# First layer of a two-layer block: the recurrence inside the query/key/value product, the gates' product inside the attention, and three projections in one phase

## Chip, cores, metric

One core of one Trainium2 chip runs the whole program. The metric is the device time of one execution in microseconds, and the verdict is the ratio of the changed kernel's time to that of the kernel before.

## What is computed

Batch 1, 512 tokens, width 1024, float32. The change lies in the mixing part of the first of two layers. The second layer (sparse attention, forgetting attention, 32 experts of which 4 are taken) follows it and is not touched.

```python
h = rmsnorm(x, norm_mix_g)
q, k, v, xr, gr, g_attn, g_rnn = split(h @ w_in)          # seven products of 1024 x 1024
# differential attention, 8 heads of 2 x 64, causal, with a bias by distance
logits = einsum('bqhcd,bkhcd->bhcqk', rmsnorm(q), rmsnorm(k)) * scale + bias
p = softmax(logits); attn = p[:, :, 0] - lam * p[:, :, 1]
attn_out = rmsnorm(einsum('bhqk,bkhe->bqhe', attn, v), subln_g)
# recurrence, per channel over time
xc = conv4(xr); r = sigmoid(xc @ w_a + b_a); i = sigmoid(xc @ w_x + b_x)   # 8 blocks of 128 x 128
a = exp(-8 r softplus(-lru_lambda)); b = sqrt(-expm1(2 log a)) * i * xc
rnn_out = scan(h_t = a_t h_{t-1} + b_t) * gelu(gr)
merged = sigmoid(g_attn) * (attn_out @ w_proj_attn) + sigmoid(g_rnn) * (rnn_out @ w_proj_rnn)
x = x + merged @ w_out
```

## The kernel before

Every large product runs in a split form: a weight block of 1024 x 512 comes by DMA into one of two slots of `weight_ring`. ScalarE copies each half of it (128 x 2048) to a rounded `split_high` (L169), VectorE subtracts to get `split_low` (L172), and TensorE makes three products for each pair of tiles (high x high, high x low, low x high). A half of a block is 48 matmuls of 128 x 128 by 512 columns; two halves make a block and fill four PSUM banks, and this text calls the work on one half a window. `Gemm.phase` runs blocks in pairs; within it each engine has its own stream of instructions and waits on semaphores. A phase is a `Block`: all engines meet at its end, so whatever runs after it waits for its slowest engine.

The mixing part is a row of such blocks, one after the other:

- `gemm.phase(2, recurrent, ...)` makes `xr` and `gr` (384 matmuls) into `XG`.
- `lru(...)` (L386 to L474): the convolution on VectorE (L411, L415), 16 plain f32 products with the gate weights `lru_wa` and `lru_wx` (L446, L448), sigmoids, exponentials, tanh and root on ScalarE (L459 to L473), and the scans (L435) and products on VectorE. Tiles are whole: [128, 8, 512].
- `gemm.phase(3, ...)` makes `QKV` (576 matmuls).
- `diff_attention(...)`: squares and sums of q and k over all of it (L666, L508), then a loop over the heads. On TensorE a head holds the scores of four query blocks q and two halves c (L586 with 64 rows, the bias by L590 through an identity), the transposes of the combined probabilities (L603), the transposes of the next head's q and k (L622) and the products with the values (L611). ScalarE does the exponentials (L676) and moves the transposes (L683, L692), VectorE the maxima (L522), the combination of two softmaxes (L529 to L534), the stores (L540) and the scaling of q and k (L546). PSUM banks 0 to 3 hold scores, 4 and 5 transposes, 6 and 7 outputs.
- The norm of the attention's output and `transpose_rows` (L1906 to L351).
- `gemm.phase(3, ...)`: the two gates (384 matmuls) and the attention's projection (192).
- `split_cols(rnn)`, a phase of 192 matmuls with `w_proj_rnn`, `split_cols(merge)`, and a phase of 192 with `w_out` whose results VectorE adds to `x_rows` (L1877).

## Time and profile before

| | us |
|---|---|
| median of three runs | 3523.51 |
| lowest, highest | 3509.86, 3536.86 |
| span of the profiled execution, first to last instruction | 3512.7 |
| its mixing part of the first layer | 47.07 to 880.35 |

The time of a run holds the span and what lies around it. For the profiled execution itself no other time than its span is given, so every sum is made on the span and then carried to the median by their distance, 10.8 us. A wait on one engine is a loss only where the stage's last engine waits with it; the granted clock of TensorE is 1.0 at 2.4 GHz and 0.5 at 1.2 GHz.

### The profile page before, as it was taken

Reading aid. Unit: us, or ns where it says so; the run is one execution under the profiler, and the core shown is the slowest. Engines: PE = TensorE matmul, PEld = TensorE weight load, DVE = VectorE, ACT = ScalarE, POOL = GpSimd, SP = SyncE. Lnnn points to the kernel's source line nnn. Section 1 sums busy time; section 2 is a strip of 40 time slices with the busy share of each in tenths; the row PEclk is TensorE's granted clock in tenths of the full one; section 3 lists DMA queues with packets and bytes.
Section 4 is the critical chain, followed back from the end, with each engine's and each line's share of the span. In section 5 each row is a group of like instructions: output and inputs, shape, how many; then the busy total and the mean of one; then the engine's idle time right before and its main releaser. Section 6 shows DMA issues by size and latency. Waiting matters only on the chain. (4 is left out here: it accounts for less than half of the span.)

```text
span 3512.7 us, 40204 instructions
## 1 busy us (share of the span) xinstructions
PE 3022.6 (86%) x12711; PEld 2354.4 (67%) x12711; DVE 1960.7 (56%) x2163; ACT 1615.2 (46%) x1820; POOL 130.6 (4%) x137
## 2 busy tenths in 40 slices
PE   6759687988789889699977399999999999999947
PEld 5548344777678768578766377777777777777725
DVE  2442443223323332333344389889898888898853
ACT  2322322321322222233352277777777777777722
POOL 0000000000000000000000200000000000000010
PEclk9979665999999999655587599999999999999968
DMA  4112000222222222300011399999999999999970
GB/s 152 60 48 96 0 0 0 72 96 72 72 76 100 88 72 61 50 1 0 0 49 40 116 357 340 359 362 349 346 361 358 341 354 353 355 343 359 357 283 24
DMA packets 282912, 607.94 MB, mean 173 GB/s; under 512 B 22391, under 2 KB 47625, under 8 KB 282778
## 3 DMA queue, kind: packets, MB, share of 16 engines
q1 hardware_dynamic: 266778, 554.53, 43.2%
q0 software_dynamic: 9152, 27.30, 2.3%
q10 hardware_dynamic: 6912, 25.17, 1.8%
q8 instruction: 45, 0.74, 0.1%
q14 instruction: 25, 0.20, 0.0%
HBM read 575.54 MB, written 31.36 MB: 173 GB/s over the span
## 5 line engine op out<-in xcount | busy, mean ns | idle before, releaser
L1415 PE MATMUL bank<-unit_high,hT_high 128*128 128x512 f32 x1680 | 681.3, 406 | 49.7 <-DVE hT_low L1497 42.8
L1486 DVE TENSOR_TENSOR unit_low<-weight_ring,unit_high 128x2048 fp32r<-128x2048 f32 x280 | 632.2, 2288 | 137.8 <-ACT unit_high L1532 137.8
L1417 PE MATMUL bank<-unit_high,hT_low 128*128 128x512 f32 x1680 | 666.6, 397 | 0.0
L1416 PE MATMUL bank<-unit_low,hT_high 128*128 128x512 f32 x1680 | 666.2, 397 | 0.0
L172 DVE TENSOR_TENSOR split_low<-weight_ring,split_high 128x2048 fp32r<-128x2048 f32 (+1 forms) x92 | 208.1, 2270 | 674.7 <-ACT split_high L169 674.7
L1532 ACT ACTIVATE unit_high<-weight_ring 128x2048 fp32r<-128x2048 f32 x280 | 520.4, 1907 | 89.5 <-DMA weight_ring<-in_w_up 79.5
L169 ACT ACTIVATE split_high<-weight_ring 128x2048 fp32r<-128x2048 f32 (+1 forms) x92 | 173.7, 1897 | 709.9 <-PE bank L152 678.7
L1415 PEld LDWEIGHTS bank<-unit_high,hT_high 128*128 128x128 f32 x1680 | 316.5, 188 | 160.7 <-DVE unit_low L1486 61.1
L1417 PEld LDWEIGHTS bank<-unit_high,hT_low 128*128 128x128 f32 x1680 | 317.0, 189 | 77.1
L1416 PEld LDWEIGHTS bank<-unit_low,hT_high 128*128 128x128 f32 x1680 | 317.3, 189 | 70.4
L1486 DVE TENSOR_TENSOR unit_low<-raw_units,unit_high 128x2048 fp32r<-128x2048 f32 x140 | 317.3, 2287 | 2.0 <-ACT unit_high L1532 1.3
L152 PE MATMUL bank<-hT_high,split_high 128*128 128x512 f32 x640 | 255.2, 399 | 27.4 <-DVE split_low L172 27.4
L1532 ACT ACTIVATE unit_high<-raw_units 128x2048 fp32r<-128x2048 f32 x140 | 262.8, 1910 | 27.1 <-ACT expert_rows L1553 21.4
L152 PE MATMUL bank<-hT_low,split_high 128*128 128x512 f32 x640 | 254.3, 397 | 0.0
L152 PE MATMUL bank<-hT_high,split_low 128*128 128x512 f32 x640 | 254.0, 397 | 0.0
L152 PE MATMUL bank<-split_high,hT_high 128*128 128x512 f32 (+1 forms) x384 | 150.6, 392 | 57.3 <-DVE split_low L172 57.3
L152 PEld LDWEIGHTS bank<-hT_high,split_high 128*128 128x128 f32 x640 | 122.7, 192 | 55.5 <-DVE split_low L172 28.3
L152 PE MATMUL bank<-split_high,hT_low 128*128 128x512 f32 (+1 forms) x384 | 149.9, 390 | 0.0
L152 PE MATMUL bank<-split_low,hT_high 128*128 128x512 f32 (+1 forms) x384 | 149.7, 390 | 0.0
L152 PEld LDWEIGHTS bank<-hT_low,split_high 128*128 128x128 f32 x640 | 122.6, 192 | 27.4
L152 PEld LDWEIGHTS bank<-hT_high,split_low 128*128 128x128 f32 x640 | 122.5, 191 | 27.3
L152 PEld LDWEIGHTS bank<-split_high,hT_high 128*128 128x128 f32 x384 | 73.8, 192 | 74.2 <-DVE split_low L172 58.7
(398 smaller groups left out, 4180.2 us busy)
## 6 DMA issues: line engine op xcount, KB each, us to landing
weight_ring<-in_w_up SPq DMA_DIRECT2D x420, 512.0 KB, 7.6
raw_units<-in_w_up SPq DMA_DIRECT2D x140, 512.0 KB, 9.2
weight_ring<-in_w_down SPq DMA_DIRECT2D x140, 512.0 KB, 9.9
raw_units<-in_w_down SPq DMA_DIRECT2D x140, 512.0 KB, 10.3
weight_ring<-in_w_in SPq DMA_DIRECT2D x36, 1024.0 KB, 7.2
expert_out<-expert_rows ACTq DMA_DIRECT2D x36, 512.0 KB, 6.7
weight_ring<-in_w_up SPq DMA_DIRECT2D x16, 1024.0 KB, 6.3
weight_ring<-in_w_down SPq DMA_DIRECT2D x16, 1024.0 KB, 6.3
```

The costliest lines, as they stand in the source:

```text
L152: mm = pe.matmul(self.bank[4 * b + j][:, 0:width], lhsT, rhs, start=start and k == 0 and n == 0, stop=stop and k == 7 and n == 2)
L169: eng.activation(self.high[:, h, :, 0:width], raw, ACT.Copy).then_inc(self.high_ready, 1)
L172: eng.tensor_tensor(self.low[:, h, :, 0:width], raw, self.high[:, h, :, 0:width].bitcast(F32), ALU.subtract)\
L1415: pe.matmul(bk, h[:, k, :], wh, start=first, stop=False)
L1416: pe.matmul(bk, h[:, k, :], wl, start=False, stop=False)
L1417: return pe.matmul(bk, l[:, k, :], wh, start=False, stop=last)
L1486: dve.tensor_tensor(ul[:, u % SPLIT, :], raw[u % RAW], uh[:, u % SPLIT, :].bitcast(F32), ALU.subtract)\
L1532: act.activation(uh[:, u % SPLIT, :], raw[r], ACT.Copy).then_inc(s["high_ready"], 1)
```

## The change

`lru`, `diff_attention`, `transpose_rows` and `split_cols` go. In their place stand three blocks.

`qkv_with_recurrence` runs the six blocks (12 windows) of the query/key/value product, and works through the recurrence in four groups of two channel tiles between the windows. Window w mod 3 decides which part of a group stands there. The products rotate over banks 0 to 5 and are all drained by ScalarE; banks 6 and 7 take the gate products. The squares and sums of q and k stand in windows 4 and 10, four pieces each through one buffer. `gelu(gr)` is applied where ScalarE drains it in the phase ahead. Tile shapes in the recurrence shrink from 128 x 4096 to 128 x 1024.

`attention_with_gates` holds the eight heads written out, with one bank for transposes, one for outputs, and two for the gates' product, whose 384 matmuls stand in pieces of 3 to 5 between the steps of the attention (`fill`). Its weight blocks are split in 16 pieces of 128 x 1024. The scaling of q and k is no longer in the heads. The bias is read at the start of this block and no longer in the norm ahead of the first product.

`projections` runs six blocks (12 windows): two with `w_proj_rnn`, two with `w_proj_attn`, two with `w_out`. The norm of the attention's output, its 32 transposes, the gates' sigmoids and the merge stand between the windows. `x` is read again from memory for the last sum, since its tile holds other data meanwhile.

```diff
+def qkv_with_recurrence(nc, sem, bank, ring, hT, vecT, XR, G, Q, K, V, w_in, w_a_dram, w_x_dram, weights_in, then):
...
+                def gate_products(t):
+                    pe.wait_ge(s["convolved"], t + 1)
+                    if t:
+                        pe.wait_ge(s["gate_ready"], 2 * t)
+                    for m, w in enumerate((wa, wx)):
+                        pe.matmul(bank[6 + m][:, :], w[:, t, :], xc[:, t % PAIR, :], start=True, stop=True)\
+                          .then_inc(s["gate_product"], 1)
+                pe.wait_ge(s["gate_w"], 32)
+                for w in range(WINDOWS):
+                    n, h = divmod(w, 2)
+                    pe.wait_ge(s["w_low_ready"], w + 1)
+                    for j in range(4):
+                        p = 4 * n + j
+                        if h == 0 and p >= BANKS:
+                            pe.wait_ge(s["drained"], p - BANKS + 1)
+                        for k in range(4 * h, 4 * h + 4):
+                            for m, (wp, xp) in enumerate(((0, 0), (0, 1), (1, 0))):
+                                mm = pe.matmul(bank[p % BANKS][:, :], hT[xp][:, k, j * P:(j + 1) * P], (high, low)[wp][:, h, k % 4, :],
+                                               start=k == 0 and m == 0, stop=k == 7 and m == 2)
+                        if h == 1:
+                            mm.then_inc(s["product"], 1)
+                        if w % 3 == 1 and j == 2:
+                            gate_products(PAIR * (w // 3) + 1)
+                    if h == 0:
+                        mm.then_inc(s["half_used"], 1)
+                    if w % 3 == 0:
+                        gate_products(PAIR * (w // 3))
...
+                def squares(m):
+                    act.wait_ge(s["drained"], 8 * (m + 1))
+                    for t in range(TT):
+                        act.wait_ge(s["summed"], TT * m + t)
+                        act.activation(sq[:, :], rows[m][:, t, :], ACT.Square).then_inc(s["squared"], 1)
...
+                for w in range(WINDOWS):
+                    if 1 <= w < WINDOWS - 1:
+                        split_high(w + 1)
+                    if w and w % 2 == 0:
+                        drain(w // 2 - 1)
+                    if w == 0:
+                        act.wait_ge(s["abs"], 1)
+                        act.activation(sp_t[:, 1, :], sp_t[:, 0, :], ACT.Exp).then_inc(s["exp"], 1)
+                    if w % 3 == 1:
+                        gates(w // 3)
+                        decays(w // 3)
+                    if w in (4, 10):
+                        squares(w // 6)
+                    if w % 3 == 2:
+                        root(w // 3)
+                    if w in (5, 11):
+                        norm_root(w // 6)
...
+                for w in range(WINDOWS):
+                    if 1 <= w < WINDOWS - 1:
+                        split_low(w + 1)
+                    if w % 3 == 0:
+                        if w:
+                            gated_output(w // 3 - 1)
+                        convolve(w // 3)
+                    if w == 0:
+                        softplus()
+                    if w % 3 == 1:
+                        gate_input(w // 3)
+                    if w in (4, 10):
+                        sums(w // 6)
+                    if w % 3 == 2:
+                        scaled_input(w // 3)
+                    if w == 7:
...
+def attention_with_gates(nc, sem, bank, ring, ident, hT, vecT, Q, K, V, GA, flat_bias, neg_lam, w_in, gates_at, weights_in, then):
...
+                def fill(count):
+                    for _ in range(min(count, TILES * 24 - filled[0])):
+                        t, m = divmod(filled[0], 24)
+                        k, part = divmod(m, 3)
+                        if m == 0:
+                            pe.wait_ge(s["w_low_ready"], t + 1)
+                            if t >= 2:
+                                pe.wait_ge(s["tile_drained"], t - 1)
+                        wp, xp = ((0, 0), (0, 1), (1, 0))[part]
+                        mm = pe.matmul(GB[t % 2][:, :], (high, low)[wp][:, t % SLOTS, k, :], hT[xp][:, k, :],
+                                       start=m == 0, stop=m == 23)
+                        if m == 23:
+                            mm.then_inc(s["tile_product"], 1)
...
+                for h in range(HEADS):
+                    last = h + 1 == HEADS
+                    turn(h, 0)
+                    fill(3)
+                    scores(h, 2)
+                    fill(3)
+                    values(h, 0)
+                    fill(3)
+                    turn(h, 1)
+                    fill(3)
+                    scores(h, 3)
+                    fill(3)
+                    if not last:
+                        turn_qk(h + 1, 0)
+                        fill(3)
+                    values(h, 1)
+                    fill(3)
+                    if not last:
+                        turn_qk(h + 1, 1)
+                        fill(5)
+                    turn(h, 2)
+                    fill(4)
+                    if not last:
+                        scores(h + 1, 0)
+                        fill(4)
+                    values(h, 2)
+                    fill(4)
+                    turn(h, 3)
+                    fill(4)
+                    if not last:
+                        scores(h + 1, 1)
+                        fill(3)
+                    values(h, 3)
+                    fill(3)
...
+def projections(nc, sem, bank, ring, ident, hT, vecT, A, x, GA, G, O, K, weights_in, then):
...
+                for w in range(WINDOWS):
+                    n, h = divmod(w, 2)
+                    pe.wait_ge(s["w_low_ready"], w + 1)
+                    src, ready = ((rT, "rnn_low"), (hT, "turn_low"), (rT, "merge_low"))[n // 2]
+                    for j in range(4):
+                        p = 4 * n + j
...
+                                    lhsT, rhs = src[xp][:, k, j * P:(j + 1) * P], wt
+                                mm = pe.matmul(bank[p % BANKS][:, :], lhsT, rhs, start=k == 0 and m == 0, stop=k == 7 and m == 2)
+                        if h == 1:
+                            mm.then_inc(s["product"], 1)
+                        if w in (2, 3):
+                            turn(4 * (w - 2) + j)
...
-            gemm.phase(1, block_pieces(ring, A["w_out"][0]), rows_of(mixT), None, residual,
-                       following=block_pieces(ring, A["w_up"][0]))
+            V = st.enter_context(nc.sbuf_tensor("values", [P, TT, D], F32))
+            gates_at = QKW + 2 * D
+            qkv_with_recurrence(nc, sem, bank, ring, hT, vecT, by_channel, G, Q, K, V, w_in, A["w_rg_a"][0], A["w_rg_x"][0],
+                                qkv_in, first_blocks(w_in, gates_at, gates_in))
+            attention_with_gates(nc, sem, bank, ring, ident, hT, vecT, Q, K, V, by_channel, flat, neg_lam, w_in, gates_at, gates_in,
+                                 first_blocks(A["w_proj_rnn"][0], 0, proj_in))
+        projections(nc, sem, bank, ring, ident, hT, vecT, A, x, by_channel, G, Q, K, proj_in,
+                    lambda sp: gemm.load_ahead(sp, block_pieces(ring, A["w_up"][0])))
+        gemm.ahead = True
```

In the product of queries, keys and values, ScalarE had the drain of a block (`QKV`, L1875) and the next halves' high parts (L169) in a loop, and register instructions:

```order
L1875 ISA
L1875 ACTIVATE QKV<-bank 128x512
L75 REGISTER_ALU
L1875 ISA
L1875 ACTIVATE QKV<-bank 128x512
L189 REGISTER_ALU
L189 COMPARE_AND_BRANCH
L169 ACTIVATE split_high<-weight_ring 128x2048 x2
L1875 ACTIVATE QKV<-bank 128x512 x4
```

Now, around windows 4 to 6, the same engine has this between the drain and the next high part (`qkv_w_high`; `x_rows` holds the recurrence's `a` here):

```order
L422 ACTIVATE qkv_i<-bank,vecT 128x512
L429 ACT_TABLE_LOAD
L429 ACTIVATE x_rows<-qkv_r,qkv_softplus 128x512 x2
L432 ACTIVATE qkv_r<-qkv_r,qkv_softplus 128x512 x2
L443 ACTIVATE qkv_squares<-queries 128x1024 x4
L408 ACTIVATE qkv_w_high<-weight_ring 128x2048
L437 ACT_TABLE_LOAD
L437 ACTIVATE qkv_r<-qkv_r 128x1024
L447 ACTIVATE qkv_rstd<-qkv_stat 128x64
L408 ACTIVATE qkv_w_high<-weight_ring 128x2048
L413 ACTIVATE keys<-bank 128x512 x4
```

The sigmoids, exponentials, tanh and the four squares now stand ahead of the high half of window 6, which a window's matmuls wait for.

In the attention TensorE had in a head (transposes of `da_comb`, scores from `da_qkT` and `biasE`, products with `QKV`):

```order
L603 MATMUL bank<-ident,da_comb 128x128 x4
L75 REGISTER_ALU
L586 MATMUL bank<-da_qkT 128x256
L590 ISA
L590 MATMUL bank<-biasE,ident 128x256
L75 REGISTER_ALU
L586 MATMUL bank<-da_qkT 128x256
L590 MATMUL bank<-biasE,ident 128x256
L611 MATMUL bank<-QKV,da_turned 128x128 x3
L611 ISA
L611 MATMUL bank<-QKV,da_turned 128x128
```

and now, between the values of one query block and the scores of a later one:

```order
L662 MATMUL bank<-values,da_turned 128x128
L615 MATMUL bank<-hT_low,da_w_high 128x512
L615 MATMUL bank<-hT_high,da_w_low 128x512
L615 MATMUL bank<-hT_high,da_w_high 128x512
L644 MATMUL bank<-ident,da_comb 128x128 x2
L615 MATMUL bank<-hT_low,da_w_high 128x512
L615 MATMUL bank<-hT_high,da_w_low 128x512
L615 MATMUL bank<-hT_high,da_w_high 128x512
L628 MATMUL bank<-da_qkT 128x512
L631 MATMUL bank<-da_bias,ident 128x256
L628 MATMUL bank<-da_qkT 128x512
```

Three matmuls of the gates' product (`da_w_high`, `da_w_low` against `hT`) now stand between any two steps of the attention, and the register and semaphore instructions of the loop are gone.

## Rows read from the trace of the kernel before

**Rows 1.** Stages: window, length, busy PE PEld DVE ACT POOL, PEclk, DMA share, GB/s

```profile
47.07:139.65 92.58, 92.57 (x384) 74.10 (x384) 20.19 (x14) 15.64 (x14) 0.00 (x0) 0.97 0.26 91
139.65:218.50 78.85, 17.20 (x33) 6.12 (x33) 61.01 (x75) 38.58 (x42) 0.00 (x0) 0.69 0.05 14
218.50:355.90 137.40, 137.03 (x576) 109.66 (x576) 32.08 (x23) 25.23 (x22) 0.00 (x0) 0.98 0.26 92
355.90:600.84 244.94, 194.59 (x560) 111.99 (x560) 97.22 (x245) 70.93 (x180) 0.00 (x0) 0.63 0.00 0
600.84:628.10 27.26, 5.61 (x32) 5.40 (x32) 17.30 (x15) 13.97 (x13) 0.00 (x0) 0.63 0.00 0
628.10:765.90 137.80, 135.72 (x576) 109.88 (x576) 30.62 (x21) 29.36 (x29) 0.00 (x0) 0.98 0.26 92
765.90:880.35 114.45, 92.23 (x384) 75.28 (x384) 43.51 (x48) 22.66 (x23) 0.00 (x0) 0.88 0.21 74
```

**Rows 2.** Two heads of the attention, the same columns

```profile
427.40:451.40 24.00, 20.51 (x72) 12.39 (x71) 10.84 (x31) 7.77 (x23) 0.00 (x0) 0.78 0.00 0
531.90:561.70 29.80, 26.45 (x72) 14.95 (x71) 10.85 (x30) 7.70 (x23) 0.00 (x0) 0.56 0.00 0
```

**Rows 3.** Timeline of VectorE in the recurrence: start us, duration us, instruction

```profile
159.03 2.32 DVE L415 SCALAR_TENSOR_TENSOR lru_xc<-XG,vecT,lru_xc 128x511 f32<-128x511 f32 x3
...
181.22 4.42 DVE L425 TENSOR_TENSOR lru_xc<-XG 128x4096 f32<-128x4096 f32 x1 [5.68 <-ACT XG L466]
...
198.84 10.03 DVE L435 TENSOR_TENSOR_SCAN lru_xc<-XG,lru_i 128x512 f32<-128x512 f32 x8
```

**Rows 4.** Timeline of ScalarE in the recurrence

```profile
173.18 0.69 ACT L459 ACTIVATE lru_r<-bank,vecT 128x512 f32<-128x512 f32 x1 [1.99 <-PE bank L446]
...
176.12 5.00 ACT L466 ACTIVATE XG<-lru_r,lru_softplus 128x512 f32<-128x512 f32 x8
...
186.19 1.28 ACT L473 ACT_TABLE_LOAD   x1
190.74 3.62 ACT L473 ACTIVATE lru_r<-lru_r 128x4096 f32<-128x4096 f32 x1 [3.27 <-DVE lru_r L428]
```

**Rows 5.** The gate weights' transfers: KB and us from issue to landing

```profile
lru_wx<-in_w_rg_x SPq DMA_DIRECT2D x1, 512.0 KB, 6.3
```

**Rows 6.** Timeline of TensorE: products with the gate weights

```profile
152.20 1.02 PE L446 MATMUL bank<-lru_xc,lru_wa 128*128 128x512 f32 x2
153.06 1.02 PE L448 MATMUL bank<-lru_xc,lru_wx 128*128 128x512 f32 x2
```

**Rows 7.** Timeline of VectorE in the output projection

```profile
848.73 2.29 DVE L172 TENSOR_TENSOR split_low<-weight_ring,split_high 128x2048 fp32r<-128x2048 f32 x1 [13.36 <-ACT split_high L169]
859.62 2.29 DVE L172 TENSOR_TENSOR split_low<-weight_ring,split_high 128x2048 fp32r<-128x2048 f32 x1 [8.59 <-ACT split_high L169]
```

**Rows 8.** The page's fifth part: the high half of a weight block

```profile
L169 ACT ACTIVATE split_high<-weight_ring 128x2048 fp32r<-128x2048 f32 (+1 forms) x92 | 173.7, 1897 | 709.9 <-PE bank L152 678.7
```

**Rows 9.** Timeline of TensorE in one head of the attention

```profile
429.27 0.48 PE L586 MATMUL bank<-da_qkT 64*128 64x128 f32 x2
...
430.88 0.91 PE L611 MATMUL bank<-QKV,da_turned 128*128 x6
433.29 0.66 PE L603 MATMUL bank<-ident,da_comb 128*128 128x128 f32 x4 [1.50 <-DVE da_comb L534]
...
439.42 0.91 PE L586 MATMUL bank<-da_qkT 64*128 64x384 f32 x2
...
440.89 0.91 PE L586 MATMUL bank<-da_qkT 64*128 64x384 f32 x2
```

**Rows 10.** Start of the last head's steps on TensorE

```profile
576.66 0.48 PE L603 MATMUL bank<-ident,da_comb 128*128 128x128 f32 x1
```

**Rows 11.** Last store of the attention on VectorE

```profile
600.55 0.29 DVE L540 COPY diff_out<-bank 128x128 f32<-128x128 f32 x1 [3.32 <-PE bank L611]
```

880 lines of the change are left out of this document (505 added, 375 removed).

## The prediction, made before the changed kernel was run

> **What bounds the kernel now.** I read the table of stages first. It splits the mixing part of the first layer (47.07 to 880.35, 833 us of the 3512.7 us span) by what TensorE does [rows 1]. Three rows are dense: 384 matmuls in 92.58 us, 576 in 137.40, and 576 in 137.80. The first two give the price of one split matmul: (137.40 - 92.58) / (576 - 384) = 0.233 us, and 3.0 us are left over per phase for its slow start. Four rows are not dense. The recurrence takes 78.85 us in which TensorE is busy for 17.20 and VectorE for 61.01. The attention takes 244.94 us with VectorE busy 97.22 and ScalarE 70.93. The norm and the transposes take 27.26 us with TensorE busy 5.61. In the last row 384 matmuls lie in 114.45 us, where 89.6 would do. The second view is two heads of the attention [rows 2]: 24.0 and 29.8 us, with a granted clock of 0.78 and 0.56. Neither TensorE nor any other engine is full there; the head is a chain from scores to maximum to exponential to combination to transpose to values. So the mixing part is a line of stages that each have one long pole, and TensorE is the engine that could be full in all of them. Everything after 880.35 is untouched, and I cost it at zero change: it begins with a norm whose input is ready at one time, in both kernels.
>
> **Part 1: the recurrence beside the QKV product.** Ahead of it nothing changes: 139.65 stays. The GELU goes from a 128x4096 pass to eight drains; ScalarE was busy 15.64 of 92.58 us [rows 1], so it hides there. The bias read that leaves the norm was not what the first product waited for (it waited for its first low half), so it brings nothing.
>
> What moves is VectorE and ScalarE work. Durations: three taps of one channel tile take 2.32 us and, with the scale ahead of them, 2.9; a 128x4096 product 4.42, so a 128x1024 one 1.1; eight scans 10.03, so 1.25 each [rows 3]. On ScalarE a sigmoid is 0.69, an exponential or tanh 5.00 / 8 = 0.63, a table load 1.28, and a 128x4096 pass 3.62, so a 128x1024 one 0.92 [rows 4]. Per group of two channel tiles and three windows VectorE has two convolutions (5.8), five 128x1024 products (5.5), two scans (2.5) and three low halves (6.9): 20.7 us, against three windows of 11.2. It fits, so in sum it is hidden. ScalarE has more table loads (three per group, 15 us over the phase) and fits too.
>
> The block starts TensorE only when both gate weights have landed, 6.3 us after issue [rows 5], while the first halves would be split 2 us earlier. I take 139.65 + 1.2 to the issue + 6.3 = 147.2. From there TensorE has 576 x 0.233 = 134.4, the slow start 3.0, and 16 gate products whose starts are 0.86 us apart [rows 6], 13.8. These are new on the path, since they stand in the dense stream.
>
> Then waits. Queues are in order, so I followed window 4, where ScalarE's squares of q stand ahead of the high half of window 6. From the start of window 4: 36 matmuls 8.4, two gate products 1.8, a sigmoid and a hop 0.9, a table load 1.3, two exponentials and two tanh 2.5: 14.9. Four times square, hop, sum, hop (0.92 + 1.1 + 0.33 = 2.35) without the last sum ends at 23.1. The high half of window 6 (1.90 on average [rows 8]) and the low half (2.29 [rows 7]) follow, 27.5 with hops. Window 6 would begin at 2 x 11.2 + 1.8 = 24.2: TensorE waits 3.3 us. Two smaller ones follow from the same delay (a drain that block 3 needs for its bank, 0.7; the convolution ahead of the gate product of window 6, 1.5): 5.5 in all. Bounds: 0, if the sums and squares overlap more than I think, to 4 x 5.5 = 22, if each group loses this. What is queued behind the squares is the drain of the previous block too, and TensorE needs its banks only two tiles later, which is inside those numbers.
>
> TensorE ends at 147.2 + 134.4 + 3.0 + 13.8 + 5.5 = 303.9. The last group does not end with it. From the start of window 10, squares and sums end at 24.3, then two products, the root, a product, two scans, the gated output, a reciprocal and four 128x1024 scalings of k: 13.2 us more, 37.5. TensorE is done at 24.2. Tail 13.3, so the block ends at 317.2 where it ended at 355.9. Saved: 38.7 us, and with it the attention's own squares, sums and scaling, which are now here.
>
> **Part 2: the gates inside the attention.** Costs of TensorE's own steps at the full clock [rows 9]. One half c of the scores with 128 columns each for score and bias takes (430.88 - 429.27) / 2 = 0.80, one with 384 and 256 takes 440.89 - 439.42 = 1.47: 0.175 per 128 columns, which puts the four query blocks at 0.80, 1.25, 1.47, 1.70 and all eight at 10.4. Six records of the values product take 0.91, 20 take 3.0. Four transposes take 0.66, the 18 of a head 3.0. Together 16.4 us. A head holds 48 gate matmuls, 11.2. Sum 27.6. The fill goes where TensorE waited, so what counts is whether the chain still keeps up. I laid the three streams of one head side by side in their order. Four places come late: the second transpose by 0.4 (behind the maxima of block 2), the third by 0.9 (VectorE holds a low piece of 1.15, which waits for its high piece on ScalarE, before that combination), the last values by 0.2, the next head's first by 0.1. For going from one kind of matmul to the other 28 times I add 0.4. Head: 29.6. Bounds: 27.6 without any wait; upwards the clock decides, see the rivals.
>
> The busy column says otherwise: 20.51 us of TensorE in the head at 0.78 [rows 2], where I count 16.4. Taken as demand it would make the head 20.5 + 11.2 = 31.7 before waits, 29 us more over seven heads, 3390. The Trainium skill ("Perfetto Trace Analysis", Identifying the Most-Contended Engine) holds matmul busy time for a bad measure of how full TensorE is, because matmuls are pipelined, and asks for the busy time of weight loads beside it. The trace agrees: weight loads fill 12.39 of the 24.0 us [rows 2], and in a dense phase 384 matmuls read as 92.57 busy though the next starts each 0.233 us [rows 1]. So I keep the distances between starts.
>
> The start of the block needs 40 gate matmuls (9.3), a slow start (3), the turns of q and k (1.3), two scores (4.1) and the chain to the first combination (about 4): 21.6. Seven heads are 207.2. The last head has 8 fills and then waits as before: it took from 576.66 [rows 10] to 600.84 [rows 11] = 24.2, and I take 22 (16 to 26). Sum 250.8. With 1.1 us between blocks, 317.2 + 1.1 + 250.8 = 569.1. Against 244.94 for the attention and 89.6 of the 137.80 that followed, this is the largest term: it saves 83.7, and 20 of it is the squares and scaling that Part 1 carries.
>
> **Part 3: the projections.** Another 1.1. Then copies of the recurrence's output and a high and a low half before the first matmul, 6.5; slow start 3.0; 12 windows. Here I take the 10.89 us between two low halves [rows 7], 0.227 per matmul, 130.7 (at 0.233: 134.4). 32 transposes at 0.165 in the stream 5.3. The norm (about 20 us on ScalarE and VectorE) lies beside windows 0 and 1, 22 us plus the start; it is needed in window 2, so it is covered. Merging beside windows 6 to 9 fits to within a microsecond: 1.5. The last sum 0.9. It is 147.9, ending at 718.1. Before, the same work filled 600.84 to 880.35 less 89.6 for the gates, 189.9: saved 42.
>
> **The sum.** 880.35 - 718.1 = 162.2 us. 3512.7 - 162.2 = 3350.5 on the span, and 10.8 more on the median of the runs, 3361.
>
> **Rivals.**
>
> A. *TensorE's clock in the attention.* The two heads had 0.78 and 0.56 although TensorE's rows fill 85% and 89% of them [rows 2]. So a fuller stream need not be granted the full clock. Against it: the first had waits of up to 1.5 us [rows 9], which the fill closes, and the dense phases have 0.97 and 0.98 [rows 1]. If heads get 0.78: 27.6 / 0.78 + 1.6 = 37.0, seven cost 52 more, 3413. If 0.56: 27.6 / 0.56 + 1.6 = 50.9, 149 more, 3510, no change.
>
> B. *ScalarE's queue in the QKV product.* If the waits of window 4 hit each group and the tail grows, the block gains nothing over 137.40 + 78.85: 38.7 us back, 3400. For it: the order is fixed and one late table load moves everything. Against: only windows 4 and 10 hold squares.
>
> C. *Slower.* The fill does not cover but adds: in-order TensorE lets the chain wait for gate matmuls at the half clock. A head is then the 29.8 of before [rows 2] plus 48 x 0.467 = 22.4 plus the pieces put into the other queues (two drains 1.4, two high 1.9, two low 2.3): 57.8. Seven cost 197 more than forecast, 3558. It turns slower from a head of 29.6 + 162 / 7 = 52.8 us.
>
> D. *Better than forecast.* No waits in any block, head 27.6, last head 16: 28 us less, 3333.
>
> **How the numbers follow.** Forecast 3361 with its own spread from D's end to 3395 (upper bound of the waits of Part 1, 16, and of Part 2, a microsecond or two per head): 0.72. A at 0.78: 0.12; A at 0.56: 0.03; B 0.09; C 0.04. The runs of before spread over 0.8%, so a change under 1% (3488 to 3559) can't be told from none. Faster 0.93, same 0.03, slower 0.04. The range runs from D's end to a little over A at 0.78: 3335 to 3425.
>
> **What would show it.** Right: the QKV block near 178 us with a wait of TensorE at window 6 for the low half and a tail of VectorE near 13; heads near 29.6 us at a clock near 1.0 with TensorE above 90% busy; the projections near 148. Wrong: a granted clock below 0.9 in the heads; waits at more windows than 6; waits of TensorE for VectorE's combination of over 1 us per step.

## The result and the profile after

The changed kernel takes 3340.1 us (median of four runs, 3336.1 to 3342.9) against 3520.1 us (3509.9 to 3536.9) for the kernel before in the same session: ratio 0.9474, 95% interval 0.9441 to 0.9507. The forecast was 3361 us. The profiled execution took 3339.42 us with a span of 3337.8 us; the clock over all of it is 0.899.

The first view is the table of stages of the changed kernel: the QKV product with the recurrence, the attention with the gates, the projections, and the rest of the program. The columns are the length of the stretch, then busy time and number of records of each engine, the granted clock, the DMA share and GB/s. It answers to [rows 1].

```profile
139.73:316.64 176.91, 152.59 (x608) 116.79 (x609) 105.95 (x112) 85.05 (x96) 0.00 (x0) 0.94 0.23 78
316.64:549.14 232.50, 217.00 (x944) 140.50 (x944) 94.50 (x240) 87.05 (x209) 0.00 (x0) 0.98 0.12 41
549.14:695.42 146.28, 138.35 (x608) 112.85 (x608) 73.04 (x78) 52.15 (x52) 0.00 (x0) 0.96 0.29 101
695.42:3337.80 2642.38, 2336.95 (x10118) 1856.88 (x10118) 1643.88 (x1697) 1379.28 (x1468) 129.96 (x131) 0.88 0.57 210
```

On the page of the profile the row of the granted clock, in 40 slices of 83 us, is

```profile
PEclk9998999989999895555875999999999999999968
```

The attention lies in the fourth to seventh slice, and none of them is under 8. The mixing part ended at 880.35 and now ends at 695.42: 184.9 us. But the span fell by only 174.9. The last row took 2632.35 us before, on the same instructions. Step by step against the forecast:

| | forecast | measured | difference |
|---|---|---|---|
| QKV stage ends (measured: the next block's first instruction) | 317.2 | 316.6 | -0.6 |
| attention stage | 251.9 | 232.5 | -19.4 |
| projections and the step to the next norm | 149.0 | 146.3 | -2.7 |
| everything behind | 2632.4 | 2642.4 | +10.0 |
| span | 3350.5 | 3337.8 | -12.7 |
| from the span to the median of the runs | 10.8 | 2.3 | -8.5 |

The second view is a middle head and the last head of the attention, in the same columns. It answers to [rows 2] and [rows 10, 11].

```profile
365.06:393.20 28.14, 26.69 (x119) 17.19 (x118) 11.76 (x30) 10.72 (x27) 0.00 (x0) 1.00 0.22 75
532.11:548.35 16.24, 12.54 (x53) 6.87 (x51) 7.28 (x20) 5.13 (x13) 0.00 (x0) 1.00 0.01 1
```

ScalarE moves the first transposed ("turned") block of each head out of PSUM at 336.89, 365.06, 393.19, 421.46, 449.63, 477.79, 505.50 and 532.11: five heads of 28.13 to 28.27 us, one of 27.71, and one of 26.61. Before, [rows 2] had 24.00 us at a clock of 0.78 and 29.80 at 0.56, without a gate matmul in them. Now 48 stand in each and the clock is 1.00.

The third view is what TensorE waited for in the QKV stage (line, releaser: us in total, times, longest).

```profile
PE bank L653 <- PEq L92: 14.8, 1, 14.8
PE bank L389 <- DMA qkv_gate_wx<-in_w_rg_x: 7.0, 1, 7.0
PE bank L389 <- DVE qkv_w_low L477: 3.1, 1, 3.1
PE bank L376 <- DVE qkv_conv L488: 0.4, 1, 0.4
```

The 7.0 is the start behind the gate weights (part of it lies ahead of this stage), the 3.1 is window 6, and the 14.8 is TensorE idle from its last product, which ends at 301.8, to the attention's first transpose (PEq is TensorE's own sequencer, which enters the next block there). What it waits for in that time is VectorE, in order of time (start, us, line, tile):

```profile
305.70 1.23 DVE L515 TENSOR_TENSOR qkv_i<-qkv_i,qkv_r 128x1024 f32<-128x1024 f32 x1 [1.12 <-ACT qkv_r L437]
306.96 2.34 DVE L517 TENSOR_TENSOR_SCAN qkv_conv<-x_rows,qkv_i 128x512 f32<-128x512 f32 x2
309.33 1.23 DVE L522 TENSOR_TENSOR recurrent_gate<-qkv_conv,recurrent_gate 128x1024 f32<-128x1024 f32 x1
310.59 0.55 DVE L534 RECIPROCAL qkv_rstd<-qkv_rstd 128x64 f32<-128x64 f32 x1
311.18 4.63 DVE L537 TENSOR_TENSOR keys<-keys,qkv_rstd 128x1024 f32<-128x1024 f32 x4
```

The last of them ends at 315.81, 14.0 us behind TensorE's last product. In the first 20 us of the attention the granted clock is then only 0.80.

### The profile page after: what moved, and what is told of

It reads as the page before. It is cut to its first block and busy times, and to the rows that moved or that the text cites. A ratio compares the mean times of both kernels' runs of the same rounds, so it can differ in the third digit from the quotient of the medians.

```text
span 3337.8 us, 39511 instructions
## 1 busy us (share of the span) xinstructions
PE 2953.5 (88%) x12711; PEld 2311.5 (69%) x12711; DVE 1951.3 (58%) x2169; ACT 1642.1 (49%) x1874; POOL 130.6 (4%) x137
## 5 line engine op out<-in xcount | busy, mean ns | idle before, releaser
L1746 PEld LDWEIGHTS bank<-unit_high,hT_high 128*128 128x128 f32 x1680 | 317.2, 189 | 160.8 <-DVE unit_low L1817 61.6
L176 DVE TENSOR_TENSOR split_low<-weight_ring,split_high 128x2048 fp32r<-128x2048 f32 (+1 forms) x60 | 135.2, 2260 | 441.3 <-ACT split_high L173 441.3
L173 ACT ACTIVATE split_high<-weight_ring 128x2048 fp32r<-128x2048 f32 (+1 forms) x60 | 112.8, 1888 | 459.4 <-PE bank L156 452.8
L156 PE MATMUL bank<-hT_high,split_high 128*128 128x512 f32 x512 | 203.9, 398 | 20.3 <-DVE split_low L176 20.3
L156 PE MATMUL bank<-hT_low,split_high 128*128 128x512 f32 x512 | 203.3, 397 | 0.0
L156 PE MATMUL bank<-hT_high,split_low 128*128 128x512 f32 x512 | 202.9, 396 | 0.0
L156 PEld LDWEIGHTS bank<-hT_high,split_high 128*128 128x128 f32 x512 | 98.2, 192 | 42.2 <-DVE split_low L176 21.0
L156 PE MATMUL bank<-split_high,upT_high 128*128 128x512 f32 x256 | 102.0, 398 | 18.4 <-DVE upT_low L2290 18.4
L1209 ACT ACTIVATE nsa_kept<-bank 128x128 f32<-128x128 f32 (+2 forms) x96 | 36.5, 380 | 161.5 <-PE bank L1162 161.4
L1877 ACT ACTIVATE gate_sigmoid<-gate_part 128x512 f32<-128x512 f32 x70 | 44.3, 633 | 129.0 <-DVE gate_part L1834 129.0
L1114 DVE TENSOR_REDUCE nsa_nmax<-bank 128x1 f32<-128x128 f32 (+2 forms) x96 | 37.6, 391 | 119.9 <-PE bank L1155 118.8
```

What stands on the lines that cost most here:

```text
L156: mm = pe.matmul(self.bank[4 * b + j][:, 0:width], lhsT, rhs, start=start and k == 0 and n == 0, stop=stop and k == 7 and n == 2)
L173: eng.activation(self.high[:, h, :, 0:width], raw, ACT.Copy).then_inc(self.high_ready, 1)
L176: eng.tensor_tensor(self.low[:, h, :, 0:width], raw, self.high[:, h, :, 0:width].bitcast(F32), ALU.subtract)\
L1114: dve.tensor_reduce(nmax[:, m % 8:m % 8 + 1], S[m % 4][:, 0:nk], AX.X, ALU.max, negate=True)\
L1209: act.activation(kept[0:rows, m % 2, 0:tiles * P], T[m % 2][0:rows, 0:tiles * P], ACT.Copy)\
L1746: pe.matmul(bk, h[:, k, :], wh, start=first, stop=False)
```

## The experiments

Three questions were open. Why was the attention shorter than forecast? Are the 10.0 us behind the mixing part the work of the change? And what do the stalls of Part 1 cost? The five runs from "The price of the matmuls between the steps" to "Part 1 undone" are single executions. The changed kernel's own runs spread over 6.8 us in one session and 8.7 in the next, so these five are read by their heads and stages, and the whole only where it moves by far more.

### Both kernels once more

No edit: the changed kernel, and the kernel before, in a second session.

> The changed kernel once more, unchanged. Open: from the start of the MLP's norm to the end the changed kernel took 2642.4 us against 2632.4 us before on the same code, and its execution lasted 1.6 us more than its span where that of before lasted 10.8 us more. Theory: both differences belong to single executions. Then this profile has a rest within 2632 to 2643 us that differs from 2642.4 by some us, a mixing part (first row at 139.7, norm of the MLP at 695.4) that repeats within 1 us, and a ratio of 0.944 to 0.951 to before. Rival: the change slows the code behind it. Then the rest is again 2642 us within 1 us here, and again 2632 us in a second profile of before.

> The kernel before once more, unchanged, for a second profile. Theory that the 10 us behind the mixing part are of single executions: the rest from the MLP's norm to the end of the span differs here from the 2632.4 us of the first profile by several us, toward 2640. Rival that the change slows the code behind it: 2632 us within 1 us again. The mixing part, 139.7 to 880.35, repeats within 2 us by either.

The changed kernel repeated: 3337.8 us, ratio 0.9481 (0.9434 to 0.9528), the mixing part 139.37 to 695.09, every head within 0.05 us of its first length, and a rest of 2640.0 us. The kernel before did not. Its single execution took 3542.19 us; the norm of the MLP began at 895.69 instead of 880.35, and the rest took 2644.9 us. One stage carries the first difference (second profile of before, the attention; its first squares begin at 355.64 instead of 357.10):

```profile
354.44:616.63 262.19, 212.59 (x560) 120.08 (x560) 97.35 (x245) 70.86 (x180) 0.00 (x0) 0.56 0.00 0
```

That is 17.3 us more than in [rows 1], at a granted clock of 0.56 instead of 0.63. What stands ahead of it in the program was 1.5 us shorter, and from the attention's last store to the norm of the MLP it was 279.1 us against 279.5. The expectation that the mixing part of before repeats within 2 us was wrong. Over the fourteen profiles of this study the code behind the mixing part took 2632.4 to 2644.9 us, and the kernel before has both ends. So the 10 us are not the change's: the first profile of before had the shortest rest of all. The expectation's 10.8 us around the span were misread too: they are the distance of that span to the median of other executions, and an execution outlasts its own span by 1.6 to 2.0 us wherever both are listed.

### The price of the matmuls between the steps

First, a third of the pieces left out, then two thirds.

```
 t, m = divmod(filled[0], 24)
...
+filled[0] += 1
+if part == 1: continue                        # two_of_three
+if part == 1 or (part == 2 and m < 23): continue   # one_of_three
```

> The gates' product leaves out one of its three terms (high weights by low input), so each piece between the steps of the attention holds a third fewer matmuls; tiles, their splits and their drains stay where they are. The output differs by that term. Theory: a head is bounded by TensorE's own work, 27.6 us with the pieces (16.4 for its steps, 48 matmuls at 0.233 us); 16 fewer matmuls take 3.7 us from each of the seven heads, which become 24.4 to 24.9 us, and the block loses 28 to 30 us. Rival: a head is set by the chain maximum, exponentials, combination, turn, values, and the matmuls fill its gaps; then heads stay within 1 us of 28.15. Rival on the clock: with less work the granted clock in the heads falls below 0.9 and the heads get no shorter or longer than 28 us.

> Of the gates' product only one term of three is computed (high by high, and the last matmul of each tile), so 17 matmuls a tile's 24 are in no piece; the output lacks the two other terms. Theory that a head is the longer of two bounds, TensorE's work (27.6 us with all the pieces, 20.6 us here) and a chain through the other engines (26.8 us with two thirds of the matmuls): heads stay at 26.8 us where the clock is 1. Rival: the matmuls of the pieces lie partly on the chain, since TensorE works its queue in order; then heads fall again, to 24 to 26 us. Where the granted clock falls below 1 a head is longer, up to 29.4 us, as three heads were with two thirds.

No theory gave all of this. With a third less (3334.9 us) the first four heads take 26.83 to 26.94 us at a clock of 1.00, 1.3 us less instead of 3.7; the next two run at 0.88 and, at 29.4 and 28.9 us, are longer than in the changed kernel, as the rival on the clock said of all:

```profile
415.87:442.72 26.85, 23.36 (x103) 14.04 (x102) 11.76 (x30) 10.71 (x27) 0.00 (x0) 1.00 0.22 79
442.72:472.15 29.43, 26.13 (x103) 16.20 (x102) 11.76 (x30) 10.72 (x26) 0.00 (x0) 0.88 0.00 1
```

The seventh head, which has no tile to split, does what the theory said: 24.5 us at 1.00 against 26.6.

With two thirds less (3331.6 us) six heads have clocks of 0.78 to 0.88 and take 27.0 to 31.0 us; the only one at 1.00, the seventh, which has no tile to split, takes 23.0. In the head from 362.10 of the first of these runs TensorE waited 2.9 us for VectorE's combination, against 1.5 us in the changed kernel. So where a head has tiles to handle, most of what the matmuls gave back was waited for, and where more gave way, the clock fell. The forecast that heads stay at 26.8 us at a clock of 1 can't be judged: the only head at 1.00 has no tile to split, and it fell from 24.5 to 23.0.

Then all pieces taken out and put behind the heads, with their splits and drains:

```
 for h in range(HEADS):
     turn(h, 0)
-    fill(3)
     scores(h, 2)
...
 fill(TILES * 24)
```

> The attention's steps in the changed order, but with none of the gates' product between them: all 16 tiles, their splits and drains, stand behind the last head. Theory: the pieces cost a head only what they add to TensorE's queue, and the product behind the heads takes 384 matmuls at 0.233 us, 90 us; a head alone keeps its chain of maximum, exponentials, combination, turn and keep, and is 22 to 25 us (before: 24.00 at clock 0.78), so the block grows from 231.7 us to 290 to 315 us. The granted clock in the heads falls to 0.6 to 0.8, as before. Rival: the chain alone is 26.8 us, the length that a head had with a third of the pieces' matmuls left out, since it is a chain of the other engines that no matmul lengthens; then 8 heads near 26.8 us, and a block above 320 us.

3454.5 us. Two heads and the product behind the last one:

```profile
364.91:396.28 31.37, 27.40 (x71) 14.97 (x71) 9.49 (x29) 7.74 (x22) 0.00 (x0) 0.55 0.00 0
396.28:426.37 30.09, 25.55 (x71) 13.69 (x71) 9.49 (x29) 7.74 (x23) 0.00 (x0) 0.61 0.00 1
...
573.00:665.00 92.00, 91.09 (x384) 72.92 (x382) 14.71 (x12) 20.95 (x28) 0.00 (x0) 0.98 0.20 69
```

The heads are 30.1 to 31.4 us (the first 33.0), longer than either theory said and longer than with 48 matmuls more. The longest single wait of TensorE in the head from 396.28 is 1.40 us, and still its clock is 0.61. Norm to norm, the mixing part is 671.9 us against 555.7 in the changed kernel, 116.2 more: 92 for the product, and 24 for heads and ends at half the clock.

Whether the clock is the reason was asked with matmuls whose sums nobody reads, in the same places, and the real product still behind the heads:

```
+pe.matmul(GB[t % 2][:, :], (high, low)[wp][:, 0, k, :], hT[xp][:, k, :], start=m == 0, stop=m == 23)
```

> The gates' product stands behind the heads as in the run with the products last, but between the attention's steps stand as many matmuls of the same size whose sums nobody reads, so 384 matmuls more than the changed kernel has. Theory: without matmuls between its steps a head ran at a granted clock of 0.55 to 0.61 and took 30.1 to 31.4 us; with them the clock is 1 and a head is 28.15 us, though it has 48 matmuls more. Then heads here are 28.0 to 28.3 us at a clock of 1, the last head 16 to 17 us, and the block 231 + 92 = 320 to 326 us against the 348.8 us with the products last. Rival: the heads with the products last are long for their own chain, not for the clock; then 384 more matmuls make them no shorter, 31 us or more.

```profile
364.00:390.65 26.65, 26.35 (x119) 17.35 (x118) 9.48 (x28) 7.75 (x23) 0.00 (x0) 1.00 0.00 0
390.65:417.30 26.65, 26.35 (x119) 17.36 (x118) 9.48 (x28) 7.75 (x23) 0.00 (x0) 1.00 0.00 1
```

3420.9 us: 34 us less with 384 matmuls more. Heads are 26.62 to 26.65 us, below the 28.0 expected. The last head took 18.6 us at a clock of 0.79, not 16 to 17, and the block 316.5 us, less than the 320 to 326 expected. The length of the heads is the find of this run: it is a head with 48 matmuls but without the handling of two tiles (two high halves, two low halves, two drains). TensorE's own work is therefore at most 26.63 us, and tile handling in the other two queues costs the changed kernel the other 1.5 us. The changed kernel says the same: its seventh head, with no split in it, took 26.61. The Trainium skill ("TensorE: Matmul & The Clock Gate", HAM oscillation — how this bites in real kernels) tells of a matmul kernel that waits for a DMA at every tile and falls back to the low clock each time, and advises to reorder its loop or to pad it, so that more matmuls stand between the waits. The traces agree that more matmuls between the waits keep the clock: 0.55 to 0.61 without them and 1.00 with them, here with waits for other engines.

### Part 1 undone

```
 pe.wait_ge(s["gate_w"], 32)                          # TensorE
+for t in range(4 * PAIR): gate_products(t)
 for w in range(WINDOWS):
...
+for g in range(WINDOWS // 3): gates(g); decays(g); root(g)      # ScalarE; VectorE alike
 split_high(0)
```

> Part 1 undone inside the changed kernel: all four groups of the recurrence run ahead of the QKV windows, everything else stays. Theory: the recurrence costs its own 72 to 79 us (78.85 before), the windows then run at TensorE's pace, 137 us, with the wait at window 6 gone or short and the same tail of 5 to 10 us for the keys' scaling, so that the block is 220 to 232 us against 177 us, 43 to 55 us more, and the attention starts that much later. Rival: most of the recurrence beside the product is hidden already by nothing but VectorE and ScalarE being idle, but the tail and stalls eat it: then the block here is below 205 us. Heads stay 28.15 us.

3395.0 us. The stage has two parts now, the recurrence and the windows:

```profile
139.00:228.78 89.78, 26.19 (x32) 8.41 (x32) 54.39 (x76) 42.59 (x51) 0.00 (x0) 0.60 0.04 12
228.78:374.77 145.99, 137.15 (x576) 109.82 (x577) 52.64 (x36) 43.66 (x47) 0.00 (x0) 0.96 0.25 87
```

The attention's first split comes at 374.77 instead of 316.64: 58.1 us more, a little above the range. The recurrence alone is slower in groups of two tiles than the 78.85 us of [rows 1], and the windows still carry squares and sums. Laying it beside the product is worth 58 us in this form, and 39 us against the kernel before. The first five heads did not move (28.13 to 28.28).

### The stalls of Part 1, three placements

The squares and sums of queries and keys stand at windows 4 and 10. First, only their place is changed, with the root and the scaling that follow them.

```
-if w in (4, 10): squares(w // 6)
-if w in (5, 11): norm_root(w // 6)
+if w in (6, 9): squares(w // 3 - 2); norm_root(w // 3 - 2)     # ScalarE; sums in the same windows
+if w in (7, 10): normalize(w // 3 - 2)                        # VectorE; the keys' stood behind the last window
```

> The squares and sums of queries and keys stand behind windows 6 and 9 of the QKV product instead of windows 4 and 10, each with its root behind it, and the scaling of the keys behind window 10. Theory: what the QKV block (177 us) has over TensorE's own work is the wait at window 6 (3.1 us) for ScalarE's queue, and the tail of VectorE behind the last product (TensorE idle 14.8 us to the next block). Then the wait at window 6 goes, the tail shrinks to the last four drains (TensorE idle 4 to 6 us), the block ends 11 to 14 us earlier, the granted clock of the attention's first 20 us rises from 0.80 towards 1, and the whole is 12 to 16 us shorter than the changed kernel (ratio to before about 0.943). Rival: ScalarE's queue is full wherever the squares stand, so that waits of the same 3 us or more appear at windows 7 to 10 for the low half, and TensorE's idle time before the attention stays above 10 us; then no more than 3 us are won.

3329.8 us (3327.4 to 3333.9). The attention starts 4.7 us earlier in its stage, not 11 to 14. TensorE's waits:

```profile
PE bank L389 <- ACT values L413: 3.8, 1, 3.8
PE bank L376 <- ACT qkv_i L422: 3.1, 1, 3.1
PE bank L651 <- PEq L92: 2.7, 1, 2.7
```

The idle time ahead of the attention went from 14.8 to 2.7 us and the clock of 316 to 336 from 0.78 to 0.97, as the theory said; but the rival was right that the stall moves. ScalarE waited 7.5 and 9.4 us for its sums, which stood behind VectorE's convolution, and everything behind the squares in its queue waited too. Two stalls took back what the tail gave; the granted clock of 240 to 260 and of 280 to 300 fell from 1.00 to 0.83.

Then the squares get two buffers and other places, and the wait for the gate weights comes later:

```
-sq = sb("squares", [P, D])
+sq = sb("squares", [P, 2, D])
+if w in (5, 8): squares(w // 3 - 1); norm_root(w // 3 - 1)     # ScalarE; sums in the same windows
+if w in (7, 10): normalize(w // 3 - 2)                        # VectorE
-pe.wait_ge(s["gate_w"], 32)                # ahead of window 0
+if t == 0: pe.wait_ge(s["gate_w"], 32)     # in gate_products
```

> The squares get a second buffer, so that ScalarE need not wait for each sum; squares, sums and root of the queries stand behind window 5's root and those of the keys behind window 8's, the scalings behind windows 7 and 10 ahead of the gates' input, and TensorE waits for the gate weights only at the first gate product. Theory: TensorE starts 3 to 4 us earlier (at the first low half, 143.6, instead of the weights' landing), the waits for ScalarE's queue (3.1 us here, 6.9 us where the squares stood behind windows 6 and 9) go, and the tail behind the last product is the last drain, so that the first split of the attention starts at 301 to 306 instead of 316.6 us, at a clock near 1, and the whole is 12 to 17 us shorter than the changed kernel (ratio to before 0.942 to 0.944). Rival: the queues shift the stall once more, and the last group of the recurrence on VectorE (8.5 us behind its decays) ends the block: then the attention starts no earlier than 309 and at most 8 us are won.

3330.9 us (3326.1 to 3332.5), ratio 0.9454 (0.9423 to 0.9484). The wait for the gate weights is gone (TensorE starts at 143.65 instead of 145.81), but stalls of 4.3 us (the convolution, before the gate product of window 9) and 4.0 us (a drain behind the squares) are new. The stall has shifted once more, as the rival said, and its bounds nearly hold: the attention starts at 308.9, 7.4 us earlier in its stage, not 11 to 16. But the last group of the recurrence does not end the block, as TensorE is idle for only 1.5 us ahead of the attention.

The third placement puts them where ScalarE idles, sums ahead of the convolution, and lets the first gate product of a pair come within the next window:

```
+if w in (6, 9): squares(w // 3 - 2); norm_root(w // 3 - 2)      # ScalarE, two buffers
+if w in (6, 9): sums(w // 3 - 2)                              # VectorE, ahead of convolve
-if w % 3 == 0: gate_products(PAIR * (w // 3))                 # TensorE
+if w % 3 == 1 and j in (0, 2): gate_products(PAIR * (w // 3) + j // 2)
```

> The squares have two buffers and stand behind windows 6 and 9, where ScalarE idled for 7 to 9 us; VectorE takes the sums ahead of the convolution there, the scalings stand behind windows 7 and 10, TensorE issues the first gate product of a pair within the next window instead of at the window's end, and waits for the gate weights only at the first one. Theory: none of the earlier stalls (3.1 us at window 6 in the changed kernel; 3.8 and 3.1 us, then 4.3 and 4.0 us, in the two others) is left, each of which cost its own length and about half of the 3 to 7 us at half clock behind it; TensorE runs from 143.6 us without a wait of more than 1 us, ends near 297, and the attention's first split starts at 298 to 301 us instead of 316.6; the whole is 16 to 21 us shorter than the changed kernel (ratio 0.941 to 0.943). Rival: a stall of 3 to 5 us appears at another window since the queues are full beside the product; then the attention starts at 305 to 309 us again.

```profile
PE bank L390 <- DVE qkv_w_low L475: 5.2, 1, 5.2
PE bank L612 <- DVE da_w_low L795: 1.7, 1, 1.7
PE bank L650 <- PEq L92: 1.5, 1, 1.5
```

3320.1 us (3316.4 to 3332.5), ratio 0.9409 (0.9364 to 0.9454). The 5.2 is the start of the stage; no wait within the windows is left. The first split of the attention comes 155.9 us into the stage instead of 176.9: 21.0 us, at the end of the expected range. The idle time removed is 1.8 (start), 3.1 and 0.4 (windows) and 13.3 (14.8 to 1.5), 18.6 in all. The clock of 220 to 240 was 0.91 in the changed kernel, behind window 6's stall, and is 1.00 here, which is 1.8 us and most of the rest.

### Two smaller orders

The first half block of the projections is split ahead of the recurrence's output (added to the version above):

```
+split_high(0)                              # ScalarE; VectorE alike
 for n in range(KT):
     act.activation(rT[0][:, n, :], G[:, n, :], ACT.Copy).then_inc(s["rnn_high"], 1)
-    if n == 3: split_high(0)
```

> As the version with the squares in the gaps, and in the projections the first half block of weights is split ahead of the eight tiles of the recurrence's output instead of behind the fourth. Theory: TensorE's wait at the start of the projections (7.5 us for the low half) becomes 4.5 to 5 us, for the low part of the first tile, and the projections' stage shrinks from 145.5 us by 2.5 to 4 us. Rival: the tiles then come late one after another (1.2 us each against 0.7 us of matmuls), TensorE waits for them by pieces at half clock, and the stage stays within 1 us of 145.5.

3316.7 us (3309.1 to 3321.0), ratio 0.9397 (0.9365 to 0.9429). TensorE's first wait fell from 7.5 to 6.1 us, from last store to the next norm it is 146.6 instead of 147.7 us: 1.2 us, between theory and rival. Without the profile it couldn't be told from nothing.

Then the combination is taken ahead of the split:

```
 # VectorE
-split_low(2 * h + 5); combine(h, 2)
+combine(h, 2); split_low(2 * h + 5)
-split_low(2 * h + 6); combine(h + 1, 0); store(h, 3)
+combine(h + 1, 0); store(h, 3); split_low(2 * h + 6)
 # ScalarE
-keep_qk(h + 1, 0); split_high(2 * h + 5)
+split_high(2 * h + 5); keep_qk(h + 1, 0)
```

> As the version with the gaps and the first half, and in the attention VectorE takes the low half of a tile behind the combination instead of ahead of it (both of a head's two), and ScalarE its high half ahead of the turns of the next head's queries instead of behind them. Theory: a head is 28.15 us where TensorE's own work with 48 matmuls in pieces is 26.63 us (the heads whose pieces no engine had to split or drain), and most of the 1.5 us between is the combination queued behind a split that waits for ScalarE (0.9 us at one turn, 0.2 us at two more, and loads of weights that wait up to 1.4 us). Then the first six heads fall to 26.6 to 27.2 us, the attention's stage by 6 to 9 us, and the whole is 22 to 31 us shorter than the changed kernel (ratio 0.936 to 0.940). Rival: the 1.5 us lie in the drains of the banks and in the load on both engines; then the heads stay within 0.4 us of 28.15.

In the changed kernel, VectorE and TensorE at the third turn of a head (start, us, line, and the idle time before it):

```profile
377.80 1.23 DVE L798 TENSOR_TENSOR da_w_low<-weight_ring,da_w_high 128x1024 fp32r<-128x1024 f32 x1 [1.91 <-ACT da_w_high L719]
378.95 0.16 DVE L814 RECIPROCAL da_rinv<-da_rsum 128x2 f32<-128x2 f32 x1
...
379.79 0.62 DVE L819 SCALAR_TENSOR_TENSOR da_comb<-da_prob,da_rinv,da_comb 128x384 f32<-128x384 f32 x1
```

```profile
380.46 0.55 PE L644 MATMUL bank<-ident,da_comb 128*128 128x128 f32 x3 [0.94 <-DVE da_comb L819]
```

VectorE idled 1.91 us for a high half that is needed only a head later, with the combination ready to go behind it. With the order turned:

```profile
341.60:368.23 26.63, 26.33 (x119) 17.34 (x118) 11.75 (x31) 10.62 (x27) 0.00 (x0) 1.00 0.22 79
368.23:394.83 26.60, 26.28 (x119) 17.34 (x118) 11.76 (x31) 10.62 (x27) 0.00 (x0) 1.00 0.00 1
```

All seven heads are 26.59 to 26.64 us, the length with unused matmuls and no tile handling. So the 1.5 us were order, not load. The attention (first split to last store) is 7.7 us shorter than in the changed kernel, and 6.6 us shorter than in the version that this one was made from: its last head, untouched, had a clock of 0.82 and took 18.5 us instead of 16.2. The kernel takes 3306.4 us (3302.3 to 3322.7), ratio 0.9395 (0.9371 to 0.9420): it beats the changed kernel by about 1% (31 to 34 us by medians of different sessions; 30.4 us by the mixing parts of the two profiles, 525.3 against 555.7). Which of the three moves did most of it was not tried apart.

## Why the prediction was right or wrong

The kernel takes 3340.1 us where 3361 was forecast, near the low end of the range. Where the 21 us lie is told part by part.

**What bounds, and the mechanism.** Right. TensorE is busy in all three stages now, with the granted clock at 0.94 to 0.98, and the saving of 185 us in the mixing part is of the size forecast (162). The rivals A, B and C did not come: no full head has a clock below 1.00 (A, C), and the block gained its 39 us (B).

**Part 1.** Right in its sum, with terms that partly cancel. The block was forecast to end at 317.2, and VectorE's last instruction ends at 315.8. The wait at window 6 is 3.1 us (3.3 forecast), the tail behind TensorE's end 14.0 (13.3). TensorE starts 1.4 us earlier than forecast, and the two small waits of 0.7 and 1.5 came as one of 0.4. What the sum did not hold is the lower clock behind the wait at window 6: 0.91 from 220 to 240, where it is 1.00 without that wait, 1.8 us. The low clock behind the tail (0.80 in the attention's first 20 us) was held, as the slow start of 3 us in Part 2. That laying the recurrence beside the product is what saves is shown by the run with Part 1 undone.

**Part 2.** This is the step that failed, by its sizes: TensorE's own work in a head and the length of the last head were priced too long, and the stage is 19.4 us shorter than forecast. Its terms:
- TensorE's own work in a head, 28.0 forecast (27.6, and 0.4 for 28 changes of the kind of matmul), at most 26.63 measured.
- Waits, 1.6 forecast (0.4, 0.9, 0.2 and 0.1), 1.5 measured as what a head takes over 26.63. 1.1 of it lies at the place named (ahead of the third combination, where the low half waits for its high half) and most of the rest at the next head's first transpose. Together with the own work 28.15 instead of 29.6, seven heads 195.2 instead of 207.2: 12.0 us.
- The last head, 22 forecast from 24.2 of before [rows 10, 11], 16.2 measured: 5.8 us.
- The start, 21.6 forecast, 20.3 measured: 1.3 us, and 0.3 us in the step to the next block.

The own work can be taken apart in a head with hardly a wait, of 0.19 us (the kernel with the splits behind, 341.32 to 367.95). Two of its steps, and the first gate matmuls behind them:

```profile
359.81 0.83 PE L659 MATMUL bank<-values,da_turned 128*128 128x128 f32 x6
360.40 0.47 PE L612 MATMUL bank<-hT_high,da_w_low 128*128 128x512 f32 x1
360.71 0.40 PE L612 MATMUL bank<-hT_high,da_w_high 128*128 128x512 f32 x1
...
361.41 0.60 PE L641 MATMUL bank<-ident,da_comb 128*128 128x128 f32 x4
361.76 0.48 PE L612 MATMUL bank<-hT_high,da_w_high 128*128 128x512 f32 x1
```

From start to start, six matmuls with the values take 0.59 us and four transposes 0.35. The prediction took 0.91 and 0.66 for them, which are the lengths of such groups [rows 9], up to the end of their last matmul, and that end overlaps with what follows. Summed over the head:

| TensorE's own steps, us | forecast | from start to start |
|---|---|---|
| scores and bias | 10.4 | 9.5 |
| products with the values | 3.0 | 2.0 |
| transposes | 3.0 | 1.5 |
| 48 gate matmuls and the changes of kind | 11.2 + 0.4 | 13.7 |
| sum | 28.0 | 26.6 |

So two errors partly cancelled: the attention's own steps were mis-sized by 3.4 us, and the pieces cost 2.1 us more, as the first matmul of a piece stands 0.31 to 0.42 us before the next where those in mid-piece stand 0.23 apart. (The 0.175 per 128 columns is a slip: (1.47 - 0.80) / 3 is 0.22, and the four costs behind it follow that.)

For the last head the prediction took a row at half the clock. This is the one of before:

```profile
576.66:600.84 24.18, 19.68 (x46) 10.62 (x46) 7.58 (x21) 4.64 (x12) 0.00 (x0) 0.50 0.00 1
```

With the products last the same end took 23.7 us, also at 0.50. With the changed kernel's pieces its length goes with the clock: 16.2 us at 1.00 in both profiles of the changed kernel, and 18.0 at 0.86 (squares behind windows 6 and 9), 18.5 at 0.82 (splits behind) and 18.6 at 0.79 (unused matmuls), where this head's steps are the same. The bound of 16 was in the range, but the value of 22 was not corrected for the clock.

The Trainium skill's rule on matmul busy time ("Perfetto Trace Analysis", Identifying the Most-Contended Engine), which the prediction weighed against the busy column, does not take that time for a measure of how full TensorE is. The trace agrees: the column would have given 31.7 us a head and the head is 28.15, and with 48 matmuls added its busy time rose from 20.51 us [rows 2] to only 26.69. But part of the 20.51 is the clock of 0.78, and the dense phase that the prediction called as a second witness shows nothing: 384 x 0.233 and the slow start of 3.0 are 92.6, just the 92.57 of the column.

**Part 3.** Right: 147.9 forecast for the projections, 145.5 measured from their first copy to the last sum, 2.4 us less. No run undid this part, so what it saves (42 forecast; by the stages, 189.9 before against 146.3 now) is read from the stages alone.

**The frame.** The sum carried 10.8 us from the span of before to its median; the changed kernel has 2.3. And the rest was costed at zero change, which is right of the code but not of two single executions: it came out 10.0 us longer against a profile that happened to be the shortest of fourteen. These two errors, -8.5 and +10.0, nearly cancelled, so what is left of the miss is the attention.

**The range.** Its lower end was rival D, 28 us below the forecast: no waits, head 27.6, last head 16. The attention was at this end through its own work and the length of the last head, not for want of waits. The low end should have held a shorter sum of TensorE's own steps too, since two of its three prices were lengths of groups and not distances from start to start.

## What to carry to other kernels

Here a chain that left TensorE gaps also took its clock, and useful matmuls put into the gaps cost less than nothing (28.15 us a head with 48 of them, 30.1 to 31.4 without). Look at the granted clock before taking a duration from a row: the last head was forecast too long from a row at 0.50. And add up a dense stream from start to start, not from the lengths of groups. Then read the clock again: with a third fewer matmuls in the gaps two of seven heads fell to 0.88. When work of another kind is slipped into the queues of a chain, put it behind the step that the next engine waits for, and where the engine idles anyway; a wait moved without looking at the other queue only comes up at another window. Before a difference of under 1% in code that did not change is explained, take a second profile of both kernels.

## What the runs showed of the hardware

Not expected was how far the clock goes. A head without gate matmuls ran at 0.55 to 0.61 and took 30.1 to 31.4 us; with 48 more matmuls it ran at 1.00 in 26.6 us. And the kernel before has part of its spread there: the same attention took 244.9 us at 0.63 in one execution and 262.2 at 0.56 in another, while the changed kernel repeated its heads to 0.05 us. Where the fill ends the spread comes back: the last head had 1.00 in some versions and 0.82 to 0.88 in others, with the same steps. The changed kernel's runs span 3334.4 to 3343.1 us, those of before 3505.9 to 3543.9.
